# Gating ahead of the splits, and two down pieces ahead of the last two steps of a 64-slot up phase

### What is the reference?

```python
def swiglu(x, w1, w3, w2):
    return (jax.nn.silu(x @ w1) * (x @ w3)) @ w2

for e in range(N_EXPERTS):
    y = y + combine[:, e:e + 1].astype(xf.dtype) * swiglu(xf, w1[e], w3[e], w2[e])
```

### What was edited?

Three things. In the list of pieces, the first two down pieces of a big phase that follows a 64-slot up phase (pieces of two steps each, so steps 0 to 3) are put ahead of the pieces of that up phase's steps 14 and 15. On ScalarE, SiLU waits only for step 14, which ends the w1 product, and stands behind up step 15 in the program, ahead of the splits put there. On VectorE the gating product stands at the same place, ahead of the splits. The bookkeeping of arrival semaphores records which releases each request waits for.

```diff
+    early = {}
+    def down_piece(q, half, j):
+        return new_piece("down", q, half, (j, min(2, HB - j)), min(2, HB - j) * D, big(q))
...
             for j in range(2 * DC):
+                if not big(q) and j == 2 * DC - 2 and big(PHASE[WORK[w + 1][1]][0]):
+                    follows = PHASE[WORK[w + 1][1]]
+                    for k in (0, 2):
+                        early[follows, k] = down_piece(*follows, k)
...
-                        v = new_piece(kind, q, half, (j, min(2, HB - j)), min(2, HB - j) * D, big(q))
+                        v = early.get(((q, half), j))
+                        if v is None:
+                            v = down_piece(q, half, j)
...
-            assert (seen_units > A_MOE + old.last) if old.big else (seen_raws > old.last)
+            if old.big:
+                seen_units = max(seen_units, A_MOE + old.last + 1)
+            else:
+                seen_raws = max(seen_raws, old.last + 1)
+            WHERE[v] = (WHERE[v][0], seen_units, seen_raws)
...
+        def gates_step(n):
+            return next(st for st in STEPS if st.kind == "up" and st.n == n and st.part == (DC - 1, 0))
...
             def silu_up(n):
-                stepped(act, last_step("up", n))
+                stepped(act, gates_step(n))
...
                 if st.kind == "up" and st.n == 1:
-                    if st.j == 0:
-                        silu_up(0)
...
                 if st.kind == "down" and st.n + 1 < PHASES:
-                    if st.j == 0:
-                        silu_up(st.n + 1)
...
+                if st.kind == "up" and st.j == 2 * DC - 1:
+                    silu_up(st.n)
                 for k in BEHIND.get(s, ()):
                     split_step_hi(STEPS[k])
...
             def gate_up(n):
+                stepped(vec, last_step("up", n))
...
                 if st.kind == "up" and st.n == 1:
-                    if st.j == 0:
-                        gate_up(0)
...
-                        if st.j == 0:
-                            gate_up(following)
...
+                if st.kind == "up" and st.j == 2 * DC - 1:
+                    gate_up(st.n)
                 for k in BEHIND.get(s, ()):
                     split_step_lo(STEPS[k])
```

More of the change, by code:

```diff
@@ L119, in new_piece @@
         return len(PIECES) - 1
-    for kind, n in WORK:
+    early = {}
+    def down_piece(q, half, j):
+        return new_piece("down", q, half, (j, min(2, HB - j)), min(2, HB - j) * D, big(q))
+    for w, (kind, n) in enumerate(WORK):
         q, a = PHASE[n]
```

### What did one profiled run look like?

How to read it: one execution, slowest core, us unless ns; L and a number is a source line. 1 busy time by engine, 2 the same in 40 slices (tenths; PEclk the granted TensorE clock), 3 DMA queues, 4 the chain that set the end, 5 groups by cost and what they waited for, 6 DMA issues and landing times.

```text
span 1227.1 us, 16270 instructions
## 1 busy us (share of the span) xinstructions
PE 1162.8 (95%) x6555; PEld 858.4 (70%) x6555; DVE 665.1 (54%) x736; ACT 559.7 (46%) x638; POOL 49.6 (4%) x93
## 2 busy tenths in 40 slices
PE   5989899999999999899998999999999989999986
PEld 5979778888879886778637748548568368386351
DVE  4866655545455422797507658038476058474053
ACT  4772454344444565476407547036355056263041
POOL 8010000000000121000000000000000000000000
PEclk9999999999999999899999999999999989999998
DMA  9632259655554421298799999999999999998993
GB/s 318 185 105 71 69 183 364 209 191 182 177 170 151 166 71 64 89 360 292 263 416 413 411 414 413 397 412 414 411 398 377 374 412 412 401 412 323 416 409 128
DMA packets 116736, 351.07 MB, mean 286 GB/s; under 512 B 8136, under 2 KB 55280, under 8 KB 116656
## 3 DMA queue, kind: packets, MB, share of 16 engines
q1 hardware_dynamic: 115552, 347.11, 74.3%
q0 software_dynamic: 1104, 2.86, 0.8%
HBM read 348.89 MB, written 1.05 MB: 285 GB/s over the span
## 4 chain that ended last, share of the span: by engine, by line
PE 84%; DMA 6%; DVE 4%; ACT 3%; POOL 2%; issue 1%; POOLq 0%; SPq 0%; DVEq 0%; ACTq 0%
PE ps L571 20%; PE ps L573 19%; PE ps L572 19%; PE ps L1664 8%; PE ps L1685 6%; DMA arena_c<-in_o_moe_w_dram 5%; PE ps L1609 3%; PE ps L1646 2%; DVE all_lo L1842 1%; PE ps L1621 1%; PE ps L1318 1%; POOL level L689 1%; PE ps L1526 1%; ACT all_hi L831 1%; PE ps L1538 1%
## 5 line engine op out<-in xcount | busy, mean ns | idle before, releaser
L1842 DVE TENSOR_TENSOR all_lo<-arena_c,all_hi 128x1408 fp32r<-128x1408 f32 (+1 forms) x120 | 170.7, 1448 | 217.4 <-ACT all_hi L831 217.3
L831 ACT ACTIVATE all_hi<-arena_c 128x1408 fp32r<-128x1408 f32 (+1 forms) x120 | 146.5, 1246 | 246.3 <-DMA arena_c<-in_o_moe_w_dram 199.9
L1842 DVE TENSOR_TENSOR all_lo<-arena_a,all_hi 128x1408 fp32r<-128x1408 f32 (+1 forms) x96 | 138.2, 1471 | 24.7 <-ACT all_hi L831 24.4
L571 PE MATMUL ps<-all_hi,xg_hi 128*128 128x512 f32 (+1 forms) x384 | 144.9, 377 | 2.9 <-ACT u_act L1080 2.9
L573 PE MATMUL ps<-all_hi,xg_lo 128*128 128x512 f32 (+1 forms) x384 | 144.8, 377 | 0.0
L831 ACT ACTIVATE all_hi<-arena_a 128x1408 fp32r<-128x1408 f32 (+1 forms) x96 | 119.2, 1262 | 56.0 <-PE ps L573 35.3
L572 PE MATMUL ps<-all_lo,xg_hi 128*128 128x512 f32 (+1 forms) x384 | 144.4, 376 | 0.0
L571 PE MATMUL ps<-all_hi,x_hi 128*128 128x512 f32 (+1 forms) x336 | 124.2, 370 | 5.1 <-ACT xn L920 2.4
L1835 DVE TENSOR_TENSOR all_lo<-arena_a,all_hi 128x2048 fp32r<-128x2048 f32 x40 | 91.4, 2289 | 58.0 <-ACT all_hi L824 58.0
L573 PE MATMUL ps<-all_hi,x_lo 128*128 128x512 f32 (+1 forms) x336 | 120.8, 360 | 0.0
L572 PE MATMUL ps<-all_lo,x_hi 128*128 128x512 f32 (+1 forms) x336 | 120.7, 359 | 0.0
(11 more groups left out here) (367 smaller groups left out, 1782.2 us busy)
## 6 DMA issues: line engine op xcount, KB each, us to landing
arena_c<-in_o_moe_w_dram SPq DMA_DIRECT2D x136, 704.0 KB, 9.9
arena_a<-in_o_moe_w_dram SPq DMA_DIRECT2D x120, 704.0 KB, 9.8
arena_c<-in_o_moe_w_dram SPq DMA_DIRECT2D x45, 1024.0 KB, 15.3
arena_a<-in_o_moe_w_dram SPq DMA_DIRECT2D x35, 1024.0 KB, 16.1
arena_c<-in_e_ffn_w_dram SPq DMA_DIRECT2D x36, 512.0 KB, 6.9
arena_a<-in_e_ffn_w_dram SPq DMA_DIRECT2D x30, 512.0 KB, 5.1
arena_a<-in_e_w_in_dram SPq DMA_DIRECT2D x24, 512.0 KB, 8.8
arena_a<-in_o_w_qkv_dram SPq DMA_DIRECT2D x12, 512.0 KB, 4.5
```

Of the source, the lines that this page charges most:

```text
L571: pe.matmul(o, a_hi, b_hi, start=first, stop=False)
L831: act.activation(unit(all_hi, st), in_ring(WHERE[v][0] + off, st.size), ACT.Copy).then_inc(hi_done, 1)
L1842: tt(unit(all_lo, st), in_ring(WHERE[v][0] + off, st.size), unit(all_hi, st).bitcast(F32), ALU.subtract).then_inc(lo_done, 1)
```

### How long did it take before?

| what | value |
|---|---|
| median of 3 runs | 1227.07 us (1226.11 to 1228.47) |
| the profiled execution: time, span | 1229.17 us, 1227.1 us |
| TensorE busy | 1162.8 us, 95% of the span |
| VectorE, ScalarE busy | 665.1 us (54%), 559.7 us (46%) |
| read from HBM | 348.89 MB, 285 GB/s over the span |
| chain that ended last | TensorE 84%, DMA 6%, VectorE 4%, ScalarE 3% |

### What happened to the run time?

The edit hardly moved the run time (+0.36%).

| what | before | changed |
|---|---|---|
| median of 16 runs each | 1229.05 us (1224.74 to 1231.95) | 1233.62 us (1229.66 to 1235.97) |
| ratio, 95% interval | | 1.0036 [1.0025, 1.0047] |
| profiled execution, span | 1227.1 us | 1232.4 us |

The account below looks back on a forecast made before the run. TensorE bounds the 128-slot phases, transfers at 411 GB/s the 64-slot up phases. Four handovers losing 1 to 2.7 us each, less 2.5 us from gating, give 1.5 to 8 us slower; about 3 taken: 1230 us, range 1224 to 1236.

Parts of the forecast that it names:

- a full queue only changes its order: Handovers from 64-slot up phases: two down pieces go ahead, the last up piece lands later; each handover loses about 1 us.
- the last up piece would land when the second down piece landed before: Handover read from the profile: landing at 1167.97, then 2.58 us and 4.1 us of work; turn at 1174.7, not 1173.67.
- The clock in the handovers: Last up steps of 64-slot phases: if the clock falls behind a wait of some 4 us, 1.7 us more is lost.
- The sum: Whole kernel: four handovers losing 1 to 2.7 us each, 2.5 us won by gating, giving 1.5 to 8 us slower.
- some handovers should keep the clock: Four handovers: not all lose the further 1.7 us, so about 3 us slower was taken from 1.5 to 8.
- The gating: Turns after two 128-slot up phases: gating product ahead of the splits removes TensorE's waits, 2.5 us less.
- two waits for the gating product: TensorE in front of the turn after two 128-slot up phases: 1.08 and 1.43 us, both should go.

### Why was the prediction right, and where its sizes were off?

The forecast was slower by about 3 us, with 1224 to 1236 us as the range; 1233.62 us was measured, 4.6 us over the kernel before. The direction and the mechanism held. Two terms of the sum were off, and a third was missing; that the total came near is in part luck, as the end of this section shows.

**The main cause: the two early down pieces.** The changed kernel took 1233.62 us, and with these pieces back in their old place and the gating kept it took 1222.38 us, so they cost 11.2 us. With them alone and the old gating it took 1240.02 us, against 1228.58 us before. The prediction said that a full queue only changes its order, and that the last up piece would land when the second down piece landed before. That is what came. A handover is counted here from the gather for a 64-slot up phase (the matmuls that pick its frames) to the turn behind it; by the traces, the four handovers hold 9.9 us of the cost. With the wait filled by matmuls, so that the clock held, the last up step of the four 64-slot phases began 54.6, 53.1, 54.8 and 52.7 us behind the gather that opens the handover; before, the second down piece landed 54.2, 52.8, 54.3 and 52.7 us behind it. In the changed kernel TensorE stands 4.1 to 5.8 us in front of up step 14, with the DMA engines full at 412 to 418 GB/s in these four stretches. What remains then is one up step and three down steps of work, where before it was the down steps alone. The Trainium skill says in "DMA: Bandwidth & Descriptors", section "Two DMAs through the same engine are not ordered", that within one queue of an engine descriptors start in order; the four pairs of times agree with that.

**The clock in the handovers: sized too kindly.** The sum gave 1.5 to 8 us; that some handovers should keep the clock was the step that chose 3. In all four the last two up steps took 6.6 to 7.7 us together, against 4.9 us for the two steps in front of the wait, at a granted clock of 0.53 in one stretch of the third. The four handovers grew by 3.7, 1.7, 1.7 and 1.8 us, 8.9 us in all, where the forecast took some 5.5 us and allowed for 4 to 10.8. Keeping TensorE at work in the wait took the kernel from 1233.62 to 1230.29 us, so the clock is worth 3.3 us of it. By the traces, the handovers with the clock held were 5.3 us longer than before, where the forecast had 4, and the clock added 3.6, where it took 1.5. The forecast also read the kernel before from its fourth handover alone, where the clock had fallen and the three down steps took 5.8 us. In the first, which now grew most, the clock had held and they had taken 4.4 us.

**The gating: put at 2.5 us, worth 7.5.** The prediction counted two waits for the gating product, 1.08 and 1.43 us. It left out a third wait that the page of the kernel before showed among the matmuls of the 128-slot up steps: 2.88 us in front of the second up part, for SiLU. That fell to 0.97 us, since SiLU asks for step 14 only, and the three steps behind it went from 7.35 to 5.9 us because the clock stayed up (granted 0.76 there before, 1.00 in the changed kernel). Those 3.4 us and the two waits make 5.9 of the 7.5 us by which the stretches outside the handovers became shorter. With the gating alone the kernel was 6.2 us faster than before, in spite of the next term.

**A term that was missing.** Between VectorE's last addition and the last normalisation the chain has 2.98 us in which VectorE waits for nothing that the profile shows, where it had 0.53. The four kernels with the new gating have 2.8 to 3.0 us, the two with the old one 0.53. What does it was not tried. The Trainium skill says in "Runtime: NRT & Kernel Launch", section "Instruction fetch mechanics", that a taken branch to a page of the program that isn't loaded waits for its fetch. VectorE does step over a loop there, and instruction packets move in that stretch, but in the trace of before as well (3, against 4 in the changed kernel's); that this is the cause is an argument, not shown.

So 8.9 us in the handovers, less 7.5 elsewhere, with 2.4 at the end, make 3.8 us; the 1.5 us that are left of the 5.3 between the two traces fall ahead of the first gather. There, from 88 to 90 us, the granted clock was 1.00 in the kernel before and 0.50 in the changed one, in a part that the change doesn't touch. In the traces of all six kernels, the two that kept 1.00 from 88 to 92 us reached the first gather at 511.1 and 511.8 us, the other four at 512.6 to 514.4 us; with one trace each, nothing shows whether this goes with the kernel or with the execution. So the forecast came out near by luck as well: it had the gating 5.0 us too small, and against that the handovers 3.4 us too small and the end and the first part at nothing.

### What carries over to other kernels?

When the transfers set the pace and the queue is full, asking for a piece sooner makes another one late: look at what is pushed back and how much work still stands behind it when it lands, and put last the piece with the least work behind it. A short wait of TensorE is paid twice if the clock falls behind it, so read the granted clock behind each wait that a change removes or makes. And test the parts of a change one by one: here the half that wins 6.2 us was hidden under the half that loses 11.2. One early piece instead of two brought 1223.84 us, as good as none within the noise (1222.38 us).

### What did the runs show of the hardware that was not expected?

Whether TensorE's clock falls behind a wait is not settled by the wait's length alone: before, behind a wait of 2.32 us in front of the first down step it fell in the fourth handover, where the three steps took 5.8 us, and not in the first, where they took 4.4 us at a clock of 1.00; in the kernel with only one early piece a wait of 3.07 us left the next up step at 2.58 us, its time at full clock. And in the four kernels with the gating product moved, VectorE's step over an unused loop near the end of the program was 2.2 to 2.5 us longer than in the two without; why is open.
